# A one-core FP32 two-block network: order of GpSimd and VectorE work at the start of both feed-forward stages, and one split of the first attention step moved to VectorE

### What is the reference?

```python
def gated_conv_ffn(x, w_gate, w_up, conv_w, conv_b, w_down):
    g = jnp.einsum('bsd,df->bsf', x, w_gate)
    g = causal_dwconv3(g, conv_w) + conv_b
    up = jnp.einsum('bsd,df->bsf', x, w_up)
    return jnp.einsum('bsf,fd->bsd', jax.nn.silu(g) * up, w_down)
```

### Which lines change?

In the first attention step, the low split of unit C0 + 3 goes from GpSimd to VectorE, where it stands ahead of the split of v. At the start of each feed-forward stage GpSimd's order becomes: T1N, first weight sum, T2, T3, scaling of tile 1, first part of T4, third weight sum, second part of T4. On VectorE the low split of P2's weight and the operand of P6 go ahead of the taps of plain tile 3; the low part of plain tile 2 goes ahead of the product of plain tile 3, and the low part of plain tile 3 goes behind the first split of the next period.

```diff
@@ dve_first @@
             rope_low(dve, 0, 0, 0)
+            dve.wait_ge(sem("w_lo"), C0 + 3)
+            w_lo(dve, C0 + 3)
             dve_v(dve, 0, "mla", 0)
@@ pool_step, step 0 @@
                 pool.wait_ge(sem("rope_lo"), 2)
-                w_lo(pool, nxt)
+                pool.wait_ge(sem("w_lo"), nxt + 1)
                 return
@@ pool_ffn @@
             scaled(0)
             pool_x_add(pool, layer, 0)
-            pool_x_add(pool, layer, 1)
+            first_sum(0, PLAIN)
+            pool_x_add(pool, layer, 2)
             pool_x_add(pool, layer, 4)
             scaled(1)
-            pool_x_add(pool, layer, 2)
+            pool_x_add(pool, layer, 1)
+            third_sum(0, PLAIN)
             pool_x_add(pool, layer, 3)
-            first_sum(0, PLAIN)
-            third_sum(0, PLAIN)
             scaled(2)
@@ dve_ffn @@
             plain_hidden(2)
-            taps(0, 3, plain_conv(3))
             seventh_low(dve, layer, 0, *ORDER[1])
             dve_x(dve, layer, "p6")
+            taps(0, 3, plain_conv(3))
             seventh_low(dve, layer, 0, *ORDER[2])
@@ dve_ffn, first_period @@
                 seventh_low(dve, layer, 0, *ORDER[4])
+                plain_low(PLAIN - 2)
                 plain_hidden(PLAIN - 1)
                 add_gate_left(0, PLAIN)
-                plain_low(PLAIN - 2)
                 seventh_low(dve, layer, 0, *ORDER[6])
                 dve_x(dve, layer, "p4")
-                plain_low(PLAIN - 1)
@@ dve_ffn, period @@
                 lo_ahead(i, fs, 0)
+                if fs == PLAIN + 1:
+                    plain_low(PLAIN - 1)
                 lo_ahead(i, fs, 1)
```

### Where does the old version spend its time?

The page is one execution under the profiler, slowest core; times in us unless marked ns, Lnnn a source line. Parts: engine busy times, 40 slices in busy tenths (PEclk is TensorE's granted clock), DMA queues, the critical chain, the costliest instruction groups (busy, mean ns, idle before and its releaser), DMA issues.

```text
span 1729.0 us, 28440 instructions
## 1 busy us (share of the span) xinstructions
PE 1690.0 (98%) x9907; PEld 1477.8 (85%) x9907; DVE 1091.0 (63%) x1967; ACT 896.6 (52%) x1685; POOL 666.2 (39%) x735
## 2 busy tenths in 40 slices
PE   7999999999999999999999999999999989999998
PEld 7788889999978888878878999888788879999887
DVE  5677867777763334575489888433346698887332
ACT  6766766666652224423456666322364466666222
POOL 4555666656530001000247888011003268885000
PEclk9999999999999999999999999999999999999999
DMA  4112123332323334133375666433232377665332
GB/s 139 53 45 62 42 62 74 76 86 74 86 71 93 93 97 147 49 95 98 97 178 134 159 159 144 122 101 100 86 98 73 106 157 165 159 157 122 100 93 91
DMA packets 298463, 179.03 MB, mean 104 GB/s; under 512 B 13967, under 2 KB 283154, under 8 KB 298354
## 3 DMA queue, kind: packets, MB, share of 16 engines
q1 hardware_dynamic: 281714, 148.69, 30.2%
q0 software_dynamic: 16448, 28.59, 9.4%
q10 hardware_dynamic: 192, 0.33, 0.1%
HBM read 147.02 MB, written 2.16 MB: 86 GB/s over the span
## 4 chain that ended last, share of the span: by engine, by line
PE 75%; DVE 13%; issue 5%; ACT 4%; DMA 1%; POOL 1%; ACTq 0%; DVEq 0%; POOLq 0%
PE ps L413 39%; PE ps L2575 19%; PE ps L1029 3%; PE ps L3077 2%; PE ps L879 2%; DVE tmp L1372 1%; DVE arena_r L1377 1%; PE ps L892 1%; DMA x_sum<-x_sum 1%; PE ps L858 1%; ACT tmp L1100 1%; PE ps L837 1%; ACT w_split L354 1%; DVE w_split L2635 1%; PE ps L1822 1%
## 5 line engine op out<-in xcount | busy, mean ns | idle before, releaser
L413 PE MATMUL ps<-arena_r,w_split 128*128 128x512 f32 x1854 | 424.9, 390 | 0.3 <-DVE arena_r L3217 0.2
L413 PEld LDWEIGHTS ps<-arena_r,w_split 128*128 128x128 f32 x1854 | 347.4, 188 | 75.1 <-DVE arena_r L3217 1.6
L413 PE MATMUL ps<-u,w_split 128*128 128x512 f32 x1641 | 399.1, 395 | 0.0
L354 ACT CAST w_split<-w_raw 128x1024 fp32r<-128x1024 f32 (+4 forms) x249 | 213.6, 875 | 305.4 <-PE ps L413 263.4
L370 DVE TENSOR_TENSOR w_split<-w_raw,w_split 128x1024 fp32r<-128x1024 f32 x149 | 182.4, 1224 | 296.8 <-ACT w_split L354 296.4
L413 PEld LDWEIGHTS ps<-u,w_split 128*128 128x128 f32 x1641 | 303.4, 188 | 62.9 <-issue 0.5
L2575 PE MATMUL ps<-xs_u,w_split 128*128 128x256 f32 x1728 | 220.3, 283 | 7.1 <-DVE w_split L2635 7.1
L2575 PEld LDWEIGHTS ps<-xs_u,w_split 128*128 128x128 f32 x1728 | 212.6, 191 | 8.6 <-DVE w_split L2635 8.3
L1980 POOL TENSOR_TENSOR tmp<-tmp 128x512 f32<-128x512 f32 x33 | 46.7, 1415 | 261.2 <-ACT tmp L1936 232.5
L1977 POOL COPY tmp<-tmp 128x512 f32<-128x512 f32 x5 | 3.2, 648 | 342.6 <-ACT tmp L1936 174.7
L368 POOL TENSOR_TENSOR w_split<-w_raw,w_split 128x256 fp32r<-128x256 f32 x168 | 121.2, 753 | 21.4 <-ACT w_split L354 21.4
(11 more groups left out here) (341 smaller groups left out, 2793.2 us busy)
## 6 DMA issues: line engine op xcount, KB each, us to landing
w_raw<-in_w_in_dram SPq DMA_DIRECT2D x118, 256.0 KB, 3.2
w_raw<-in_w_ffn_down_dram SPq DMA_DIRECT2D x64, 256.0 KB, 3.0
w_raw<-in_w_ffn_gate_dram SPq DMA_DIRECT2D x52, 256.0 KB, 3.2
w_raw<-in_w_ffn_up_dram SPq DMA_DIRECT2D x46, 256.0 KB, 3.1
w_raw_b<-in_w_ffn_gate_dram SPq DMA_DIRECT2D x36, 256.0 KB, 3.3
w_raw_b<-w_raw_b POOLq DMA_DIRECT2D x36, 256.0 KB, 4.3
w_raw<-w_raw POOLq DMA_DIRECT2D x36, 256.0 KB, 3.9
w_raw<-in_w_in_even_dram SPq DMA_DIRECT2D x32, 256.0 KB, 3.1
```

Source lines behind the costliest of these rows:

```text
L354: ins = act.copy(dst, src)
L413: last = pe.matmul(out_ap, w_tile(c, ws, k - n0), moving(k, ms), start=start and n == 0, stop=stop and n == len(total) - 1, skip_group_che ...
```

### How long did it take before?

| | |
|---|---|
| median of 3 runs | 1730.15 us (1729.53 to 1731.33) |
| profiled execution's own time | 1730.66 us |
| span in the profile | 1729.0 us |
| TensorE busy | 1690.0 us (98%) |
| VectorE busy | 1091.0 us (63%) |
| ScalarE busy | 896.6 us (52%) |
| GpSimd busy | 666.2 us (39%) |
| granted TensorE clock, mean | 0.997 |

### What was expected?

TensorE was taken to bound the kernel, so only its waits could be won back: 1.0 to 2.5 us per feed-forward stage, 3.6 us for both, first step 0. 1730.15 - 3.6 = 1726.5 us, between 1722.0 and 1731.0.

### What happened to the run time?

Change in run time: +0.24%.

| | before | after |
|---|---|---|
| median | 1729.67 us (15 runs, 1729.05 to 1732.00) | 1733.69 us (15 runs, 1733.07 to 1736.07) |
| ratio of times, after to before | | 1.0024, 95% interval 1.0017 to 1.0031 |
| profiled execution's own time, span | 1730.66 us, 1729.0 us | 1733.69 us, 1732.0 us |
| TensorE busy | 1690.0 us | 1689.8 us |
| granted clock, mean | 0.997 | 0.996 |

A forecast was written before the change was run, and what follows sets the result against it.

The forecast's parts named there:

- P6 gains about 1 us of its wait and no more.: Feed-forward stages: with silu of tile 3 later and the cast of P6's weight behind it, TensorE's wait for P6 shrinks about 1 us.
- The collision of VectorE's split with GpSimd's scaling stays.: Feed-forward stages: VectorE's 3.80 us split and GpSimd's scaling from 910.19 shift together, so most of their collision stays.
- With T2's transfer ahead of T3 and T4 this wait should go, and silu, scaling and the first split behind it come about 1 us sooner.: Feed-forward: ScalarE's 2.59 us wait for T2 should go, bringing silu, scaling and the first split about 1 us sooner.
- The strongest way to a slower time: Feed-forward: GpSimd waits before T4's second part, tile 2's scaling comes 2 us later per stage: 1734 us; slower's chance 0.12.
- Up to 0.7 of its 1.1 us: Sum at L2961, each feed-forward stage: taking tile 3's low part off its path wins up to 0.7 of 1.1 us.
- The first step counts 0.: First attention step: VectorE's split ends near 61.8 rather than 63.04, but v's split then ends near 63.0; gain 0.

### Why was the prediction wrong?

The forecast was a gain of 3.6 us; the kernel became 4.0 us slower. It held that the change could only win back some 11 us of TensorE's waits at the start of the two feed-forward stages. The main cause of the loss is that two edits, the taps of plain tile 3 on VectorE and the order on GpSimd, made the splits for the paired parts later: TensorE's waits for them grew from 9.0 to 12.6 us. With the taps of plain tile 3 moved alone the kernel took 1732.37 us against 1729.68; with GpSimd's order changed alone, 1731.52 against 1729.68. In the changed kernel, putting the taps back gave 1730.82, moving the second part of T4 behind the scaling of tile 2 gave 1730.63, and both together gave 1727.92 against the 1733.69 of the change, 5.8 us less. Each of these has an interval of some 1.6 us to either side. (Times of the first stage in the changed kernel are given below with 1.24 us to be added where they stand beside the kernel before: its profiled execution came into the stage earlier by that.)

- *"P6 gains about 1 us of its wait and no more."* This step failed: a gain was counted where the late taps alone cost 2.7 us (1732.37 against 1729.68). GpSimd's order alone cost 1.8 us; the intervals do not rank the two. The sum saw that silu of tile 3 would come later with its taps, and that the cast of P6's weight stands behind silu, but priced the delay below the gain. The two operations put ahead of the taps took 1.14 and 2.31 us in the trace. The taps began 4.6 us later as seen from the stage's start, and the part P6 too: TensorE waited 4.94 us in one piece there, instead of 1.13 us ahead of P6 and 2.02 us ahead of P5. P6's split began 2.7 us later (910.97 + 1.24 against 909.49) and took 1.9 us longer, and these two make up the 4.6 us. With the taps moved alone that wait was 4.96 us.
- *The collision of VectorE's split with GpSimd's scaling stays.* It stayed, but hit another split: P6's took 2.57 us instead of 0.68, and P5's, 3.80 us before, took 0.68. Both engines start on their own orders, so a shift of one chooses another victim. With T4's second part moved behind the scaling of tile 2, GpSimd's scaling of tile 3 began at 913.57, behind both splits, and they took 0.97 and 0.68 us; that is likely part of why this one edit gave back 3.1 us. On such collisions the Trainium skill, "SBUF — State Buffer", section "SBUF: two separate sides", says that a VectorE operation with two inputs in SBUF and a GpSimd operation that reads SBUF exclude each other for a whole instruction. The trace agrees: the split that began at 910.97 ended at 913.54, 0.57 us after GpSimd's scaling (911.06 to 912.97); a split nothing holds up takes 0.68 us. By the recorded starts the split was first by 0.09 us, so these do not tell which of the two waits.
- *"With T2's transfer ahead of T3 and T4 this wait should go, and silu, scaling and the first split behind it come about 1 us sooner."* This step failed too. The wait went, and silu of tile 2 came 0.6 us sooner (899.59 + 1.24 against 901.45), but the scaling behind it came 1.65 us later and GpSimd's first split 1.0 us later (903.87 + 1.24 against 904.12). T2 was read 0.6 us sooner, no more, because the DMA that adds T1N to T2 needs T1N to have landed. T1N's own DMA was issued at 882.08, GpSimd stood 5.33 us for it (the profile names ScalarE, but what this transfer needs from there was done by 887.67; in the second stage the profile names the DMA) and issued at 890.09, that is 891.33 with the 1.24 us; before it was 891.23. Meanwhile the scaling of tile 1, now behind this wait, began 2.7 us later (891.47 + 1.24 against 889.99).
- *The strongest way to a slower time*, 1734 us, named a true mechanism: GpSimd stands before T4's second part until the first has landed, and the scaling of tile 2 is late. It stood 6.26 us, and the scaling was 1.65 us late, where the forecast had 2. But GpSimd's order alone cost 1.8 us and not 4; that the kernel came out so near 1734 us is luck, since the late taps, which were counted as a small gain, made the rest. Its chance of 0.12 was too low. The change moves the first part's issue from 885.36 to 892.71 + 1.24, and in the kernel before GpSimd could issue the second part 9.45 us behind the first (at 894.81, after standing for it). That puts the second part at some 903.4 and the scaling behind it, where the kernel before has 902.21: much of the delay could have been worked out from the kernel before.
- *"Up to 0.7 of its 1.1 us" at the sum at L2961.* The term was misplaced. A total by line does not say when: both waits stand at the end of a stage (at 1091.52 and 1593.07 in the kernel before), not at its start, and they are 2.2 us before and after.
- *The first step counts 0.* In the trace this is nearly right: TensorE's wait there fell from 1.2 to 1.0 us. The split of v, now second, ended 0.7 us later than before and not 1.4 (61.44 against 61.64, and the changed kernel is 0.88 us earlier here). With the first step's split and the moved low parts alone the kernel took 1731.30 us against 1729.85, with an interval of the ratio (0.9998 to 1.0016) that holds 1; whether these parts cost something in all is open.

From TensorE's last plain product to the second paired tile, where the waits have ended, the two stages took 60.97 us before and 65.33 us after, 4.36 us more. Not all of that is waiting: the waits for splits grew by 3.6 us. The rest goes with the granted clock behind the longer wait, an estimated 1 us. In the first stage a clock below full cost about as much in both kernels (1.7 us). In the second it cost more. The table of stretches there, before (columns: stretch, its length, TensorE busy and instructions, granted clock, DMA share, GB/s):

```profile
1416.00:1417.00 1.00, 1.00 (x11) 1.00 0.01 2
1417.00:1418.00 1.00, 1.00 (x6) 0.53 0.00 0
1418.00:1419.00 1.00, 1.00 (x6) 0.50 0.19 53
1419.00:1420.00 1.00, 1.00 (x7) 0.50 1.11 332
1420.00:1421.00 1.00, 1.00 (x9) 0.76 0.47 139
```

The same, of the changed kernel:

```profile
1417.00:1418.00 1.00, 1.00 (x5) 0.50 0.48 82
1418.00:1419.00 1.00, 1.00 (x7) 0.50 0.08 10
1419.00:1420.00 1.00, 1.00 (x7) 0.50 0.00 0
1420.00:1421.00 1.00, 1.00 (x6) 0.50 0.00 0
1421.00:1422.00 1.00, 1.00 (x7) 0.50 0.42 116
```

At a granted clock of 0.50 (1.2 GHz of 2.4) TensorE does 6 or 7 of these products in a microsecond instead of 11. Before, it was granted less than full clock from 1417 to 1421, worth 0.47 + 0.50 + 0.50 + 0.24 = 1.7 us; after, the five microseconds from 1417 to 1422 are worth 2.5 us, and the two beside them some 0.3 more.

What stays open: how much of the 1.8 us of GpSimd's order is the wait for T4 and how much is the wait for T1N ahead of the scaling of tile 1; the T1N wait was not taken away by itself.

### What carries over to other kernels?

When an operation is moved ahead on an engine that works strictly in order, price what now stands behind it by the longest chain that leaves it (here: taps, silu, cast, split, product), with the durations that the operations have in that place, not their undisturbed ones. An early issue of a dependent transfer is not early if its input lands when it did before: take the landing time of the transfer ahead of it, and count what the waiting engine holds up. Look up the time of a wait in the timeline before putting it on a stretch.

### What was not expected of the hardware?

The granted clock can halve behind short waits too. In the kernel before, TensorE waited 1.14 us and 2.30 us ahead of P6 and P5 of the second stage, worked from 1415.65 on, and was granted 0.53 from 1417, while it worked. So the waits at the start of a stage can cost more than their own length: 1.7 us on top of some 4.6 us there. It is not certain to happen. With GpSimd's order changed alone TensorE waited 1.14 and 2.32 us at the same place, and the clock stayed at 1.00 all through that stage's start. With the taps put back and T4's second part behind the scaling, the first stage kept 1.00 until a wait of 2.57 us and then lost 1.7 us to the clock; in the second stage the same wait of 2.57 us left the clock at 1.00. In three traces (T4's second part behind the scaling, both put back, and the first step's split with the moved low parts alone) another such spell of 1.7 us stands at 733 to 739, where TensorE's only wait in the 10 us before is 0.17 us, and it is missing from the other traces. Since one execution of each kernel was profiled, lengths taken from a trace can differ by such a spell.
